# Gather from split residual rows, interleaved with expert 0's gate, with 30 matmuls into an unread bank

### Which function is being tuned?

```python
h = h + mix @ w_out[l]
u2 = _rmsnorm(h, norm2_g[l])
h = h + hier_moe(u2, ...)

def hier_moe(u, w_rg, b_rg, w_re, b_re, w_g, w_u, w_d):
    xt = u.reshape(B * L, D)
    p_group = jax.nn.softmax((xt @ w_rg).astype(f32) + b_rg.astype(f32), axis=-1)
    g_idx = jnp.argmax(p_group, axis=-1)
    p_g = jnp.max(p_group, axis=-1)
    ...
    p_e = jax.nn.softmax(e_logits, axis=-1)
    top_v, top_i = lax.top_k(p_e, TOP_K)
    top_v = top_v / jnp.sum(top_v, axis=-1, keepdims=True)
    ...
    for g in range(N_GROUPS):
        hg = jax.nn.silu(jnp.einsum('nd,edf->nef', xt, w_g[g])) * jnp.einsum('nd,edf->nef', xt, w_u[g])
        y = y + jnp.einsum('nef,efd->nd', hg * combine[:, g, :, None].astype(hg.dtype), w_d[g])
```

### Which lines change?

- The gather reads the residual itself, not normalised rows. It is split into `rh` (ScalarE) and `rl` (VectorE) quarter by quarter, beside the output projection.
- The gain of the norm is multiplied in where the gathered rows leave PSUM (`g2x`). The row's 1/rms is gathered for each expert by two small matmuls more, copied to `rscale` and applied in the Silu and in the product of gate and up.
- The route finds the top two from the logits. The exponentials leave the chain to the ranks, and the weights are worked out at the end. The ranks' matmuls read float32r. Subtracting the first two expert units moves behind the routing.
- The gather uses five banks and goes quarter by quarter, with expert 0's gate units between the quarters.
- 18 matmuls of 128x512 into bank 0, which nobody reads, stand between logits and ranks, and 12 between ranks and gather.
- The slot rows of the next expert are read out at the first unit of a step instead of the ninth.

```diff
+        def gather_bank(k):
+            return bank[(2, 3, 4, 5, 1)[k % 5]]
...
+            pool.dma_start(g2x[:, :].rearrange("p (q i) -> p q i", i=4),
+                           norm2_g[0].rearrange("(q p i) -> p q i", p=P, i=4),
+                           allow_slow_non_contiguous=True).then_inc(routers_in, 16)
...
+            def rows_hi(n):
+                act.wait_ge(resid_ready, n + 1)
+                for t in range(TT):
+                    act.copy(rh[:, t, 512 * n:512 * (n + 1)], resid[:, t, 512 * n:512 * (n + 1)]).then_inc(rh_ready, 1)
             def squares(n):
-                act.wait_ge(resid_ready, n + 1)
-                for t in range(TT):
-                    ins = act.activation(u2[:, t, 512 * n:512 * (n + 1)], resid[:, t, 512 * n:512 * (n + 1)],
-                                         ACT.Square, accum_out=sq2[:, t, n:n + 1])
-                ins.then_inc(quarters_sq, 1)
-            def resid_t(n):
-                for i in (2 * n, 2 * n + 1):
-                    act.wait_ge(u2_t, i + 1)
-                    act.copy(u2t[:, 2 * i:2 * i + 2, :].rearrange("p k l -> p (k l)"),
-                             bank[4 + i % 2][:, :]).then_inc(u2t_a, 1)
+                if n:
+                    act.wait_ge(quarters_sq, TT * n)
+                for t in range(TT):
+                    act.activation(sq_out[:, t, :], resid[:, t, 512 * n:512 * (n + 1)],
+                                   ACT.Square, accum_out=sq2[:, t, n:n + 1]).then_inc(quarters_sq, 1)
+            def resid_t(i):
+                act.wait_ge(u2_t, i + 1)
+                if i >= 4:
+                    act.wait_ge(logit_parts, i // 2 - 1)
+                k = 2 * i % (KD // 2)
+                act.copy(u2t[:, k:k + 2, :].rearrange("p k l -> p (k l)"), bank[4 + i % 2][:, :]).then_inc(u2t_a, 1)
...
+            resid_t(4)
+            resid_t(5)
+            hi_unit(act, U_EXP)
+            rows_hi(D // 512 - 1)
+            resid_t(6)
             squares(D // 512 - 1)
             root(5, stat2[:, 0:TT], stat[:, 0:TT])
-            resid_t(D // 512 - 1)
-            hi_unit(act, U_EXP)
             hi_unit(act, U_EXP + 1)
...
-            for n in range(D // 512):
-                act.wait_ge(u2_ready, TT * (n + 1))
-                for t in range(TT):
-                    act.copy(u2h[:, t, 512 * n:512 * (n + 1)], u2[:, t, 512 * n:512 * (n + 1)]).then_inc(u2h_ready, 1)
-            for k in range(0, KD, 2):
+                own(act.activation(rt["ge"][:, t, :], rt["gp"][:, t, :], ACT.Exp, bias=esum[:, t:t + 1],
+                                   accum_out=esum[:, 2 + t:3 + t]))
+            act.wait_ge(route_d, 3)
+            for t in range(TT):
+                own(act.activation(rt["pe"][:, t, :], rt["sel8"][:, t, :], ACT.Exp, bias=esum[:, 4 + t:5 + t],
+                                   accum_out=esum[:, 6 + t:7 + t]))
+                own(act.activation(rt["pt"][:, t, :], rt["top"][:, t, 0:2], ACT.Exp, bias=esum[:, 4 + t:5 + t]))
+            act.sem_inc(route_a, 1)
+            def gathered_out(k):
                 act.wait_ge(xall_mm, k + 1)
-                ins = act.copy(xall[:, k, 0:2 * SEQ], bank[2 + k % 4][:, :])
-                ins.then_inc(xall_a, 1)
+                act.activation(xall[:, k, 0:2 * SEQ], gather_bank(k)[:, :], ACT.Copy,
+                               scale=g2x[:, k:k + 1]).then_inc(xall_a, 1)
...
+                act.activation(gate_sb[:, :], gate_sb[:, :], ACT.Silu, scale=rscale[:, 0:1]).then_inc(silu_e, 1)
...
+            def first_rows_hi(q, r):
+                ks = slice(4 * q, 4 * q + 4)
+                (expert_rows_hi(SLOTS * r, ks)).then_inc(xs0_hi, 1)
+            for q in range(4):
+                gathered_out(4 * q)
+                gathered_out(4 * q + 2)
+                act.wait_ge(xall_d, 2 * q + 2)
+                act.wait_ge(xall_a, 2 * q + 2)
+                first_rows_hi(q, 0)
+                if q in (1, 2):
+                    hi_of(act, first_unit(1 + q, 0))
...
+            def rows_lo(n):
+                for t in range(TT):
+                    dve.wait_ge(rh_ready, TT * n + t + 1)
+                    dve.tensor_tensor(rl[:, t, 512 * n:512 * (n + 1)], resid[:, t, 512 * n:512 * (n + 1)],
+                                      rh[:, t, 512 * n:512 * (n + 1)].bitcast(F32), ALU.subtract).then_inc(rl_ready, 1)
...
+            dve.wait_ge(u2_t, 8)
+            dve.wait_ge(logit_parts, 2)
+            dve.tensor_copy(u2t[:, 6:8, :].rearrange("p k l -> p (k l)"), bank[5][:, :]).then_inc(u2t_d, 1)
+            dve.wait_ge(resid_ready, D // 512)
+            rows_lo(D // 512 - 1)
...
-            def normed(n):
-                s = slice(512 * n, 512 * (n + 1))
-                for t in range(TT):
-                    dve.scalar_tensor_tensor(out=u2[:, t, s], in0=resid[:, t, s], scalar=stat2[:, t:t + 1],
-                                             in1=g2b[:, s], op0=ALU.mult, op1=ALU.mult).then_inc(u2_ready, 1)
-            def normed_lo(n):
-                s = slice(512 * n, 512 * (n + 1))
-                dve.wait_ge(u2h_ready, TT * (n + 1))
-                dve.wait_ge(u2_ready, TT * (n + 1))
-                for t in range(TT):
-                    dve.tensor_tensor(u2l[:, t, s], u2[:, t, s], u2h[:, t, s].bitcast(F32),
-                                      ALU.subtract).then_inc(u2l_ready, 1)
...
-            own(dve.tensor_reduce(esum[:, 8:10], rt["sel8"][:, :, :], AX, ALU.max))
-            dve.tensor_scalar(esum[:, 4:6], esum[:, 8:10], -1.0, None, ALU.mult).then_inc(route_d, 1)
-            normed(0)
-            dve.wait_ge(route_a, 2)
-            own(dve.reciprocal(esum[:, 10:12], esum[:, 2:4]))
-            own(dve.reciprocal(esum[:, 12:14], esum[:, 6:8]))
-            own(dve.tensor_tensor(rt["pe"][:, :, :], rt["pe"][:, :, :],
-                                  esum[:, 12:14][:, :, None].broadcast_to([P, TT, 8]), ALU.mult))
-            for t in range(TT):
-                own(dve.max(rt["top"][:, t, :], rt["pe"][:, t, :]))
-                own(dve.max_index(tix[:, t, :], rt["top"][:, t, :], rt["pe"][:, t, :]))
+            beside(dve.max(rt["top"][:, 0, :], rt["sel8"][:, 0, :]))
+            own(dve.max(rt["top"][:, 1, :], rt["sel8"][:, 1, :]))
+            beside(dve.max_index(tix[:, 0, :], rt["top"][:, 0, :], rt["sel8"][:, 0, :]))
+            own(dve.max_index(tix[:, 1, :], rt["top"][:, 1, :], rt["sel8"][:, 1, :]))
...
+            dve.tensor_tensor(mm[:, :, :], rt["m0"][:, :, :], rt["m1"][:, :, :], ALU.add).then_inc(route_d, 1)
+            dve.tensor_scalar(esum[:, 0:TT], rt["gm"][:, :, 0], -1.0, None, ALU.mult).then_inc(route_d, 1)
+            dve.tensor_scalar(esum[:, 4:6], rt["top"][:, :, 0], -1.0, None, ALU.mult).then_inc(route_d, 1)
...
+                dve.scalar_tensor_tensor(out=up_sb[:, :], in0=up_sb[:, :], scalar=rscale[:, 0:1], in1=gate_sb[:, :],
+                                         op0=ALU.mult, op1=ALU.mult).then_inc(h_ready, 1)
...
+                dve.tensor_copy(rscale[:, :], bank[7][0:SLOTS, 1:2]).then_inc(rscale_ready, 1)
...
+            def gathered_out(k):
+                dve.wait_ge(xall_mm, k + 1)
+                dve.tensor_scalar(xall[:, k, 0:2 * SEQ], gather_bank(k)[:, :], g2x[:, k:k + 1], None,
+                                  ALU.mult).then_inc(xall_d, 1)
...
+            lo_unit(dve, U_EXP)
             picked(0)
-            for n in range(D // 512):
-                normed_lo(n)
             lo_unit(dve, U_EXP + 1)
-            for t in range(TT):
-                for k in range(2):
-                    own(dve.tensor_scalar(esum[:, 20 + 2 * t + k:21 + 2 * t + k], rowno[:, :],
-                                          float(k * SEQ + t * P) - BIG, None, ALU.add))
-                own(dve.tensor_scalar(rt["t32"][:, t, :], rt["m1"][:, t, :], esum[:, 21 + 2 * t:22 + 2 * t], None, ALU.mult))
-                own(dve.scalar_tensor_tensor(out=rowid[:, t, 0:E], in0=rt["m0"][:, t, :],
-                                             scalar=esum[:, 20 + 2 * t:21 + 2 * t], in1=rt["t32"][:, t, :],
-                                             op0=ALU.mult, op1=ALU.add))
-            dve.memset(empty[:, :], BIG).then_inc(rows_ready, 1)
-            dve.wait_ge(rows_ready, 1)
-            for k in range(1, KD, 2):
-                dve.wait_ge(xall_mm, k + 1)
-                dve.tensor_copy(xall[:, k, 0:2 * SEQ], bank[2 + k % 4][:, :]).then_inc(xall_d, 1)
+            for q in range(4):
+                gathered_out(4 * q + 1)
+                gathered_out(4 * q + 3)
+                first_rows_lo(q, 0)
+                if q in (1, 2):
+                    lo_of(dve, first_unit(1 + q, 0))
...
+                        if j == 0:
+                            dve.wait_ge(h_ready, n)
+                            slots_rows(n + r, e)
+                            picked(e + 1)
...
-                        if j == 8:
-                            slots_rows(n, e)
-                            picked(e + 1)
...
```

(240 more changed lines are left out.)

59 lines of the change are left out of this document (22 added, 37 removed).

### What does the profiler show before the change?

One profiled execution on the slowest core, in us unless ns is written; L12 is line 12 of the kernel. 1 busy time (PEld: TensorE's weight loads), 2 busy tenths in 40 slices (PEclk: granted clock), 3 DMA queues, 4 the chain that ended last, 5 costly groups with the idle time before them and its releaser, 6 DMA issues.

```text
span 1586.4 us, 22785 instructions
## 1 busy us (share of the span) xinstructions
PE 1455.1 (92%) x6798; PEld 1007.0 (63%) x6798; DVE 1222.8 (77%) x1542; ACT 1024.4 (65%) x1336; POOL 305.7 (19%) x106
## 2 busy tenths in 40 slices
PE   6999999999995889999999999999999999999981
PEld 4999999989884655555555555555555555555550
DVE  4664455655546689989998999899989998998974
ACT  4554434435444577878787878778777878787852
POOL 3000000000000003222422232223223322323230
PEclk9999999999996999999999999999999999999996
DMA  9854555636651389999999999999999999999964
GB/s 214 217 150 129 133 139 155 160 107 213 211 184 55 146 341 404 406 406 395 406 403 412 399 409 406 407 397 401 409 412 402 400 413 408 400 404 408 393 287 160
DMA packets 172797, 487.88 MB, mean 308 GB/s; under 512 B 14080, under 2 KB 112432, under 8 KB 122304
## 3 DMA queue, kind: packets, MB, share of 16 engines
q1 hardware_dynamic: 169120, 478.52, 79.9%
q0 software_dynamic: 3632, 8.76, 1.9%
HBM read 480.94 MB, written 18.87 MB: 315 GB/s over the span
## 4 chain that ended last, share of the span: by engine, by line
PE 69%; DVE 17%; issue 11%; DMA 1%; DVEq 1%; ACT 0%; SPq 0%; ACTq 0%; POOLq 0%
PE bank L1835 14%; DVE lo L415 11%; PE bank L1814 10%; PE bank L1815 8%; PE bank L1550 6%; PE bank L1552 6%; PE bank L1551 6%; DVE yrow L1417 3%; PE bank L1825 3%; PE bank L1853 2%; PE bank L1826 2%; PE bank L1760 2%; PE bank L1758 2%; PE bank L1759 2%; PE bank L1803 1%
## 5 line engine op out<-in xcount | busy, mean ns | idle before, releaser
L415 DVE TENSOR_TENSOR lo<-raw,hi 128x1024 fp32r<-128x1024 f32 x636 | 733.4, 1206 | 3.8 <-ACT hi L409 3.3
L409 ACT CAST hi<-raw 128x1024 fp32r<-128x1024 f32 x636 | 631.5, 1047 | 92.0 <-PE bank L1815 86.0
L1814 PE MATMUL bank<-hi,xs 128*128 128x512 f32 x1024 | 437.5, 427 | 48.7 <-DVE lo L415 45.3
L1815 PE MATMUL bank<-lo,xs 128*128 128x512 f32 x1024 | 406.9, 397 | 0.0
L1814 PEld LDWEIGHTS bank<-hi,xs 128*128 128x128 f32 x1024 | 193.4, 189 | 188.4 <-DVE lo L415 147.7
L374 DVE TENSOR_TENSOR lo<-raw,hi 128x1024 fp32r<-128x1024 f32 x134 | 163.2, 1224 | 191.1 <-ACT hi L366 190.7
L644 POOL DMA_INDIRECT expert_rows<-yrow,idx x32 | 206.4, 6449 | 523.5 <-DVE yrow L1417 507.6
L366 ACT CAST hi<-raw 128x1024 fp32r<-128x1024 f32 x134 | 139.5, 1048 | 182.7 <-PE bank L1552 140.9
L1550 PE MATMUL bank<-uh,hi 128*128 128x272 f32 (+1 forms) x784 | 227.6, 290 | 2.9 <-DVE lo L374 2.9
L1835 PE MATMUL bank<-raw,hf 128*64 128x512 f32 x512 | 226.6, 595 | 0.0
L1551 PE MATMUL bank<-ul,hi 128*128 128x272 f32 (+1 forms) x784 | 224.4, 286 | 0.0
(11 more groups left out here) (304 smaller groups left out, 1243.2 us busy)
## 6 DMA issues: line engine op xcount, KB each, us to landing
raw<-in_w_exp_gate_dram SPq DMA_DIRECT2D x128, 1024.0 KB, 7.9
raw<-in_w_exp_up_dram SPq DMA_DIRECT2D x128, 1024.0 KB, 6.8
raw<-in_w_exp_down_dram SPq DMA_DIRECT2D x128, 1024.0 KB, 7.9
raw<-in_w_in_dram SPq DMA_DIRECT2D x48, 1024.0 KB, 6.0
raw<-in_w_out_dram SPq DMA_DIRECT2D x16, 1024.0 KB, 5.0
yk<-expert_rows SPq DMA_DIRECT2D x8, 512.0 KB, 8.0
resid<-in_x_dram SPq DMA_DIRECT2D x1, 2048.0 KB, 9.1
resid<-in_x_dram POOLq DMA_DIRECT2D x1, 2048.0 KB, 10.7
```

What stands on the lines that cost most here:

```text
L409: act.copy(hi[(u.h0 + s) % SPLIT][:, :], raw[u.slot][:, s * HALF:(s + 1) * HALF]).then_inc(hi_ready, 1)
L415: dve.tensor_tensor(lo[(u.h0 + s) % SPLIT][:, :], raw[u.slot][:, s * HALF:(s + 1) * HALF], hi[(u.h0 + s) % SPLIT][:, :].bitcast(F32), ALU. ...
L1814: pe.matmul(bank[b][:, :], x, part(hi[g], i % 2, 512), start=(q == 0 and i == 0), stop=False)
L1815: ins = pe.matmul(bank[b][:, :], x, part(lo[g], i % 2, 512), start=False, stop=(q == 3 and i == 3))
```

### How fast was the old version?

| | before |
|---|---|
| time, median of 3 runs | 1586.04 us (1585.06 to 1590.84) |
| time of the profiled execution | 1588.13 us |
| its span | 1586.4 us |
| mean granted TensorE clock | 0.975 |
| PE busy (matmul) | 1455.1 us, 92% |
| DVE busy | 1222.8 us, 77% |
| ACT busy | 1024.4 us, 65% |
| DMA | 487.88 MB, mean 308 GB/s |

### What was expected?

Where the change acts, around route and gather, the prediction took TensorE to be waiting for VectorE. 1586 - 20 for that stretch + 4 for the added copy in the steps = 1570 us, range 1562 to 1579.

### Faster or slower?

Run time went up by 3.4%.

| | before | after |
|---|---|---|
| time, median | 1586.39 us (1585.06 to 1590.84) | 1642.9 us (1632.68 to 1645.19) |
| ratio | | 1.0339 (95% interval 1.0291 to 1.0386) |
| span of the profiled execution | 1586.4 us | 1641.3 us |
| mean granted TensorE clock | 0.975 | 0.936 |
| PE busy | 1455.1 us | 1524.7 us |

The kernel became slower by 3.4%. VectorE's work hardly changed, while TensorE is busy 70 us longer and its clock is lower. First the stretch that the change was meant for: the timeline of the kernel after, with the lines that answer to the earlier trace rows.

The account below looks back on a forecast made before the run.

Parts of the forecast that it names:

- the strongest way to the slower side: Expert steps: slot rows ahead of the result sums make TensorE wait 0.7 us more each, 22 us, 1588 us; slower: 0.03.
- my own 4 us for the added copy: Expert steps: one more 64x1 copy on VectorE in each, 31 steps of 0.1 to 0.2 us, about 4 us.
- I expected 20 us: Between projection and first expert: expert 0's last up unit subtracted near 534 instead of 553.8 us, 20 us gained.
- where I had forecast 12: Route before the gather: earlier logits and a shorter chain to the mask start the gather near 499.5 instead of 511.45.
- I expected 34.5 us: Gather to expert 0's last up unit: gather starts near 499.5, gate ends near 525, last up subtraction near 534.
- The mixing: Gather and expert 0's gate: 64 and 32 matmuls take 22.6 us, with evictions and 16 halves to subtract beside them.
- The 3 us that I had added for waits: Gather and gate of expert 0: 3 us allowed for waits on top of 22.6 us of matmuls.
- cost 3 us at the lower clock: Filler matmuls before the ranks: over about when the mask is ready; at the lower clock all 18 cost some 3 us.

### Why was the prediction wrong?

I predicted 1570 us (1562 to 1579) and the kernel takes 1642.9.

**The main cause.** The changed kernel lets VectorE read out slot rows, scales and picks behind the first unit of each expert step instead of behind the ninth. The block takes 0.45 us there, and with 0.26 us of longer work ahead of the first unit it makes TensorE's wait for the step's third unit of weights 1.79 us instead of 1.08. After that wait the granted clock falls to the lower of its two levels in 26 of the 30 full steps. Three runs show it:

- With this block moved behind the fifth unit, and all else of the change kept, the kernel took 1583.1 us instead of 1642.9, with a wait of 1.34 us and a clock of 1.00 in the steps.
- With the wait left as long on VectorE's side, but filled with eight unread matmuls on TensorE, it took 1584.2 us.
- The kernel before with nothing but a 0.73 us operation on VectorE at this place, and a wait of 1.75 us, took 1663.9 us instead of 1586.7.

The lower clock costs the changed kernel 57.1 us: from the first expert's native matmuls to the last expert's it takes 1033.5 us, and 976.4 us with the eight unread matmuls in the wait.

The Trainium skill, TensorE: Matmul & The Clock Gate, A second HAM failure mode: psum-queue depth-cycling, describes a kernel whose TensorE idles briefly between groups of matmuls, often enough that its clock swings between half and full rate. The trace agrees: 0.63 us for a matmul that takes 0.40 us in other parts of the same step, and a mean of 0.92.

**The step that failed.** I named the block in front of the result sums as the strongest way to the slower side, but priced it as a wait alone: 0.7 us in 31 steps, 22 us, so 1588 us (which left out my own 4 us for the added copy; with them that sum is 1592). The price failed. The wait by itself costs nothing: a step takes 31.77 us with a wait of 1.34 us, with one of 1.79 us where the clock did not fall, and with the wait filled. What it costs is the clock that falls behind it, 57.1 us, and this term was missing from the forecast and from the rival. That the wait grew by 0.71 us, as I had said, was in part luck: the block made 0.45 us of it, and the other 0.26 us came from the product with the scale, which I had not counted. I gave a slower kernel a chance of 0.03. VectorE's rows of one step showed it nearly without gaps, so whatever was put ahead of the third unit had to come out on TensorE. TensorE's own timeline in the kernel before had a pause there already, 1.08 us. I had looked at the clock only around the gather, where it was 0.50, and took its 1.00 in the steps as given.

**The added work in a step.** I counted one 64x1 copy, 0.1 to 0.2 us a step and about 4 us in all. With the clock at 1.00 a step takes 31.77 us instead of 31.45: 0.32 us, in 30 steps 9.6 us. VectorE's rows of one step show where most of it lies, before and then after:

```profile
902.51 0.67 DVE L1400 TENSOR_TENSOR up_sb<-bank,up_sb 64x512 f32<-64x512 f32 x1
903.28 0.68 DVE L1403 TENSOR_TENSOR up_sb<-gate_sb,up_sb 64x512 f32<-64x512 f32 x1
903.89 4.61 DVE L415 TENSOR_TENSOR lo<-raw,hi 128x1024 fp32r<-128x1024 f32 x4
```

```profile
912.03 0.68 DVE L1452 TENSOR_TENSOR up_sb<-bank,up_sb 64x512 f32<-64x512 f32 x1
913.00 0.74 DVE L1456 SCALAR_TENSOR_TENSOR up_sb<-up_sb,rscale,gate_sb 64x512 f32<-64x512 f32 x1 [0.29 <-DVE up_sb L1452]
```

From the sum of the up halves to the next `lo`, VectorE took 1.38 us before (902.51 to 903.89) and takes 1.64 us (912.03 to 913.67): the product with the scale takes 0.74 instead of 0.68 us, and 0.29 us of waiting for the sum stands before it, where the gap was 0.10. The copy adds about 0.07 us, as it overlaps its neighbour (915.94 to 916.01).

**The gain between projection and first expert.** I expected 20 us. Expert 0's last up unit is done 10.4 us earlier. The parts:

- From the end of the output projection to the gather the gain came as forecast: 483.2 to 511.45 before, 486.2 to 502.89 after, so 28.2 became 16.7 us: 11.5 us won where I had forecast 12. Here the mechanism held, rows split ahead and a shorter chain.
- From the gather's start to the end of the last up unit I expected 34.5 us, and it took 40.5, against 42.35 before. The mixing gained 1.9 us instead of 8. In the changed kernel VectorE subtracts two expert units before its first copy out of the gather's banks, so TensorE waits 3.55 us at 511.48 and then runs 0.63 us matmuls at the lower clock; the mean in 512 to 522 us is 0.72. The 3 us that I had added for waits did not cover this.
- The projection itself ended 3.0 us later. In 120 to 170 us, in the mixer, where TensorE has no pause, the clock is 0.95 after the change and 1.00 before. With the block moved it is 0.97, and the projection ended 1.0 us later than before. What causes this was not tried.

**The account.** In the two profiled executions: 10.8 us earlier at the first native matmuls, 9.6 us for longer steps, 57.1 us for the clock, gives +55.9 us; 54.9 were measured, and the last step is 0.9 us shorter.

**The fillers.** I had them end about when the mask is ready, and cost 3 us at the lower clock. They ended about 1.6 us after the mask (499.04 against 497.4). With the block moved the kernel took 1583.1 us with them and 1581.0 without: they cost about 2 us (95% interval 0.4 to 3.5) and gained nothing.

### What carries over to other kernels?

When an engine is close to being the bottleneck of a loop, look at what is put ahead of the piece that TensorE waits for, even if the same work is only moved within the step. Where TensorE has a pause in every pass, ask whether a longer pause lets the granted clock fall, and look for the place in the loop with slack; here moving 0.45 us of work four units on gave back 60 us of 1643. Unread matmuls paid here in the pause that the clock falls after (59 us); in front of work that a chain is waiting for they cost about 2 us.

### What did the runs show of the hardware?

- The step from harmless to harmful was narrow. Pauses of 1.08 us (the kernel before) and 1.34 us (the changed kernel with the block moved) left the clock at 1.00 in 700 to 1500 us; pauses of 1.75 us (the kernel before with the added operation) and 1.79 us (the changed kernel) at the same place brought the mean to 0.92.
- The loss is many times the delay: 0.73 us of VectorE work in each step cost 77 us in 31 steps, 2.5 us a step.
- With the same pause in every step, the fall comes in 26 of 30, and what it costs varies: steps of 31.8, 33.0 and 34.5 us stand in the changed kernel.
- In the changed kernel and its variants the clock also fell in the mixer, at about 120 to 170 us, with TensorE busy all of the time by the profile (50.00 of 50.00 us, mean clock 0.95 to 0.98). No run here explains it.
